# VectorE's order of maximum, mixing and branch operations in a differential attention block

**Trace summary.** The page is one execution under the profiler, slowest core; times in us unless marked ns, Lnnn a source line. Parts: engine busy times, 40 slices in busy tenths (PEclk is TensorE's granted clock), DMA queues, the critical chain, the costliest instruction groups (busy, mean ns, idle before and its releaser), DMA issues.

```text
span 2569.9 us, 32282 instructions
## 1 busy us (share of the span) xinstructions
PE 2546.1 (99%) x12681; PEld 2131.9 (83%) x12681; DVE 1390.9 (54%) x2139; ACT 977.5 (38%) x1254; POOL 77.1 (3%) x61
## 2 busy tenths in 40 slices
PE   8999999999999999999999999999999999999999
PEld 7888888988877888888888888899888778888887
DVE  6887437745355558532368852487342646553323
ACT  4222226544256452222242221356342554422212
POOL 0000002300000000000000000031000000000000
PEclk9999999999999999999999999999999999999999
DMA  8864232223142247322347732232222323242222
GB/s 282 260 227 161 98 115 79 83 70 96 57 115 63 70 147 244 100 98 97 125 145 229 234 120 99 82 101 77 91 83 76 89 66 115 99 131 98 98 88 76
DMA packets 260548, 307.16 MB, mean 120 GB/s; under 512 B 18087, under 2 KB 233515, under 8 KB 260436
## 3 DMA queue, kind: packets, MB, share of 16 engines
q1 hardware_dynamic: 259460, 304.69, 36.9%
q10 hardware_dynamic: 976, 0.89, 0.1%
HBM read 303.44 MB, written 2.45 MB: 119 GB/s over the span
## 4 chain that ended last, share of the span: by engine, by line
PE 96%; DVE 1%; SPq 1%; DMA 1%; ACT 0%; issue 0%
PE psum L651 28%; PE psum L653 28%; PE psum L652 28%; PE psum L923 1%; PE psum L925 1%; PE psum L924 1%; PE psum L1107 1%; PE psum L671 1%; PE psum L1123 1%; PE psum L1087 1%; PE psum L989 1%; PE psum L1005 1%; DMA first_ada_w<-in_w_ada 1%; PE psum L805 1%; PE psum L1070 0%; SPq L575 0%
## 5 line engine op out<-in xcount | busy, mean ns | idle before, releaser
L651 PE MATMUL psum<-u_hi,w_both_hi 128*128 128x512 f32 (+1 forms) x2064 | 793.6, 385 | 0.7 <-DVE u_lo L1873 0.7
L653 PE MATMUL psum<-u_hi,w_both_lo 128*128 128x512 f32 (+1 forms) x2064 | 783.9, 380 | 0.0
L652 PE MATMUL psum<-u_lo,w_both_hi 128*128 128x512 f32 (+1 forms) x2064 | 783.0, 379 | 0.0
L1846 DVE TENSOR_TENSOR w_both_lo<-raw,w_both_hi 128x2048 fp32r<-128x2048 f32 x180 | 413.8, 2299 | 497.9 <-ACT w_both_hi L1307 497.0
L1307 ACT ACTIVATE w_both_hi<-raw 128x2048 fp32r<-128x2048 f32 x180 | 342.2, 1901 | 606.8 <-PE psum L653 606.7
L651 PEld LDWEIGHTS psum<-u_hi,w_both_hi 128*128 128x128 f32 x2064 | 388.3, 188 | 80.3 <-issue 8.4
L653 PEld LDWEIGHTS psum<-u_hi,w_both_lo 128*128 128x128 f32 x2064 | 388.2, 188 | 74.3
L652 PEld LDWEIGHTS psum<-u_lo,w_both_hi 128*128 128x128 f32 x2064 | 388.6, 188 | 70.2
L1839 DVE SCALAR_TENSOR_TENSOR ada_acc<-ada_w,cond,ada_acc 128x256 f32<-128x256 f32 x448 | 217.3, 485 | 16.0
L651 PE MATMUL psum<-w_both_hi,g_hi 128*128 128x512 f32 x576 | 224.1, 389 | 0.0
L652 PE MATMUL psum<-w_both_lo,g_hi 128*128 128x512 f32 x576 | 224.1, 389 | 0.0
(11 more groups left out here) (378 smaller groups left out, 3227.5 us busy)
## 6 DMA issues: line engine op xcount, KB each, us to landing
raw<-in_ffn_w_up SPq DMA_DIRECT2D x88, 1024.0 KB, 5.0
ada_w<-in_w_ada SPq DMA_DIRECT2D x64, 1024.0 KB, 5.0
raw<-in_w_in SPq DMA_DIRECT2D x52, 1024.0 KB, 5.2
raw<-in_ffn_w_down SPq DMA_DIRECT2D x44, 1024.0 KB, 4.9
raw<-in_w_branch SPq DMA_DIRECT2D x12, 1024.0 KB, 5.0
first_ada_w<-in_w_ada SPq DMA_DIRECT2D x8, 1024.0 KB, 13.4
raw<-in_w_out SPq DMA_DIRECT2D x8, 1024.0 KB, 4.9
raw<-in_s_w_glu SPq DMA_DIRECT2D x4, 1024.0 KB, 5.0
```

What stands on the lines that cost most here:

```text
L651: pe.matmul(dst, hi, rhi, start=first, stop=False)
L652: pe.matmul(dst, hi, rlo, start=False, stop=False)
L653: return pe.matmul(dst, lo, rhi, start=False, stop=last)
L1846: v.tensor_tensor(w_lo[s][:, :], raw[s][:, :], w_hi[s][:, :].bitcast(F32), SUB).then_inc(lo_split[s].sem, 1)
```

**Starting point.**

- Median of 3 runs: 2574.06 us (2568.38 to 2574.97)
- Profiled execution, time: 2571.96 us
- Profiled execution, span: 2569.9 us
- TensorE matmul busy: 2546.1 us, 99%
- VectorE busy: 1390.9 us, 54%
- ScalarE busy: 977.5 us, 38%
- Granted TensorE clock, mean: 0.998 of full speed

**Task.**

```python
def hybrid_mixer(u, ...):
    proj = u @ w_in
    (g_q, g_k, g_v, g_r, g_a, d_q, d_k, d_v, s_u, gate_logits) = jnp.split(proj, offsets, axis=-1)
    y_gla = gla_mixer(...)
    y_diff = diff_attention(...)
    y_s5 = s5_mixer(...)
    gates = jax.nn.sigmoid(gate_logits)...
    merged = (gates[:, :, 0] * (y_gla @ w_branch[0])
              + gates[:, :, 1] * (y_diff @ w_branch[1])
              + gates[:, :, 2] * (y_s5 @ w_branch[2]))
    return merged @ w_out

def diff_attention(q, k, v, lam_vecs, lam_init, norm_g, rel_bias):
    for blk in range(L // Q_BLOCK):
        s, e = blk * Q_BLOCK, (blk + 1) * Q_BLOCK
        logits = jnp.einsum('bmqd,bmkd->bmqk', qm[:, :, s:e], km[:, :, :e])
        logits = jnp.where(dist >= 0, logits + bias, -jnp.inf)
        p = jax.nn.softmax(logits, axis=-1).reshape(bsz, DIFF_HEADS, 2, Q_BLOCK, e)
        a = p[:, :, 0] - lam * p[:, :, 1]
        outs.append(jnp.einsum('bhqk,bhkd->bhqd', a, vh[:, :, :e]))
    ...
```

**Modification.** In both layers VectorE takes the maximum of block 0 before it computes the low half of the chunk bg0, where it did so after it. In every block it then does the branch tile of the block before behind the maximum, the mixing and the copy of the mean squares (`head_keep`), and no longer ahead of them. No operation is added, removed or changed in size.

```diff
--- before.py
+++ after.py
@@ -2649,15 +2649,12 @@
                 heads_norm(L, 0)
                 for k in range(4):
                     split_tile(L, YGA, k, yga_lo, yga_hi, gr[:, k, :])
-                split_chunk(L, "bg0")
 
                 v.wait_ge(first_bias_loaded.sem, first_bias_loaded.of(L, 16 * P // BIAS_COPIES))
                 diff_max(L, 0)
+                split_chunk(L, "bg0")
                 for i in range(DIFF_HEADS * TB):
                     hd, qb = divmod(i, TB)
-                    for name, k in BESIDE_DIFF[i - 1] if i else ():
-                        if name[0] == "b":
-                            branch_tile(L, name, k, 4 * int(name[-1]) + k)
                     if i + 1 == TB:
                         v.wait_ge(bias_loaded.sem, bias_loaded.of(L, 16 * P // BIAS_COPIES))
                     if i + 1 < DIFF_HEADS * TB:
@@ -2665,6 +2662,9 @@
                     diff_mix(L, i)
                     if hd and qb == 1:
                         head_keep(L, 4 + hd - 1, 7)
+                    for name, k in BESIDE_DIFF[i - 1] if i else ():
+                        if name[0] == "b":
+                            branch_tile(L, name, k, 4 * int(name[-1]) + k)
                     if i in BESIDE_SPLIT:
                         split_chunk(L, BESIDE_SPLIT[i])
                 split_chunk(L, "gd3")
```

**Forecast.** TensorE was taken to bound the kernel. Removing 5.3 us of stops and 5.0 us of slowed clock gave 10.3 us off 2574.06, 2563.8, rounded up to 2564 us; range 2559 to 2571 us.

**Outcome.** About level: a run takes 0.21% less time than it did.

| | before | after |
|---|---|---|
| Median | 2569.10 us of 10 runs (2568.38 to 2574.97) | 2563.82 us of 10 runs (2563.25 to 2567.35) |
| Profiled execution, time and span | 2571.96 and 2569.9 us | 2566.06 and 2564.3 us |
| TensorE matmul busy | 2546.1 us | 2543.3 us |

The ratio is 0.9979, with a 95% interval of 0.997 to 0.9988. The kernel became 5.3 us faster, 0.21%, in the class within 0.3%. The first three runs of before had a median of 2574.06 us; of all ten, six lie between 2568.38 and 2569.20 us and four between 2571.41 and 2574.97. The kernel after shows the same pattern: six runs between 2563.25 and 2563.88 us, four between 2565.50 and 2567.35 us.

What follows compares the result with a forecast made beforehand.

Steps and rivals of the forecast that it cites:

- the sum: Both layers: 5.3 us of stops plus 5.0 us of clock, 10.3 us taken off 2574.06 us.
- TensorE bounds the kernel, and it stops at one place: Attention: TensorE, busy in nearly all of the span, stops once per layer, at block 1's transposes, 5.3 us over both layers.
- The new order, with the branch operations behind the maximum and the mixing, takes 1.4 us out of the path to the mixing of block 1: VectorE, layer 0: a branch pair of about 1.4 us leaves the path between gg2's low half and block 1's mixing.
- The other 1.3 us go through the first maximum: Block 0's maximum precedes a 2.28 us split; exponential nearly 2 us sooner, then table load and gg2's high half: 1.3 us.
- the term of 5.3 us for the whole stop: TensorE's wait at block 1's transposes was to go entirely in both layers, for 5.3 us.
- The clock falls behind the stop, and full clock gives 5.0 us: Behind both stops, clock 0.68 for 5.30 us and 0.52 for 6.90 us; full clock there would take 5.0 us less.
- The low half of the chunk bg0, now behind the first maximum, is ready at 739.4 us, just in time for its first product near 739.8: Layer 0: pushed back by one maximum to about 739.4, still in time for the first product near 739.8.
- Moved branch operations only come later and cost nothing elsewhere: Other attention blocks: the moved branch operations only come later; their bank is wanted again three blocks on.

**Why the prediction landed on the time and missed the gain.**

The main cause of the measured outcome: TensorE is busy in 99% of the span, and in the attention of each layer it stood still once, for 2.66 us, until VectorE had mixed the probabilities of block 1. The change shortens this stop by 1.80 us per layer (2.66 to 0.85, both layers alike), 3.6 us in all, and TensorE's path loses nothing elsewhere. That is the fixed part of the 5.3 us between the medians (2569.10 and 2563.82). The lowest runs of each kernel, in which it had the least of everything that comes and goes, follow the stops: 2561.40 us with none, 2563.25 with 1.7, 2566.21 and 2566.84 with 4.4, and 2567.22 with 5.3 us of stops. The last is the lowest of 48 runs of the kernel before; the others are the lowest of 5, 10, 11 and 11. In the ten runs of before that were timed for the result the lowest is 2568.38 us.

The prediction said 2564 us and the median is 2563.82. That closeness was luck: it forecast a gain of 10.3 us and 5.3 came, which is 0.21%, where its likeliest class (0.62) was faster by over 0.3%. It started from 2574.06 us, the median of three runs, and over ten runs the same kernel had 2569.10. Two errors of 5 us cancelled. They are partly one thing: in the later runs of the kernel before, every time above 2572 us goes with a mean granted clock of 0.997 or below, so a base near 2574 us probably held falls of the clock that most runs do not have, and the sum took such falls off again. Step by step:

- "TensorE bounds the kernel, and it stops at one place." Right. It was read from the row of TensorE's waits, 5.3 us in two times.
- "The new order, with the branch operations behind the maximum and the mixing, takes 1.4 us out of the path to the mixing of block 1." Right in mechanism and near in size: with the branch operations of block 1 moved alone, the stop went from 2.66 to 1.34 us. Incomplete in one respect: in that run a new stop of 0.84 us came up in block 2, as two branch pairs then stood in a row. The whole change moves the next pair too and avoids it.
- "The other 1.3 us go through the first maximum: the exponential starts nearly 2 us sooner, and with it ScalarE's table load and gg2's high half", the half of a weight chunk for which VectorE waits before its low half and the maximum of block 2. This step failed, and with it the term of 5.3 us for the whole stop. The exponential did start 2.04 us sooner, but the high half only 0.48. The table load for the sigmoid stood right behind the exponential before, at 740.13 with no idle time, and looked as if it followed it whenever that came. In the program a wait for TensorE's tile, an instruction of its own, stands ahead of that load, since the sigmoid behind it carries another wait, and after the change ScalarE idles 1.58 us for that tile and then loads the table. With the first maximum moved alone the stop was 2.18 us, which is 0.48 less. With one sigmoid of one column put ahead of that wait, so that the load ran during it, the stop was gone in both layers and the median was 2561.87 us. The stop would go entirely, said the prediction; 0.85 us per layer are left, 1.7 in all, so its 5.3 us came out as 3.6.
- "The clock falls behind the stop, and full clock gives 5.0 us." The mechanism is right, the size was off, and it was priced as if every run paid it. In the profiled execution of before the mean granted clock was 0.68 and 0.52 of full speed behind the two stops, 0.5 being the lower of its two levels (1.2 and 2.4 GHz). With the same instructions at full clock in the kernel after for comparison, this cost 1.36 and 2.83 us, 4.2 in all and not 5.0. In another execution of the same kernel it fell behind one of the two, for 1.36 us. Over four stops of 2.65 us it fell three times, over two of 2.18 once, over six between 0.84 and 1.34 never. The Trainium skill ("TensorE: Matmul & The Clock Gate", Part 1: The HAM clock gate) says that idling sends TensorE's clock down, and that the moment of a switch, measured there on the way up, varies from run to run; the falls behind stops agree with the first, and stops of equal length and unequal outcome are in keeping with the second on the way down.
- "The low half of the chunk bg0, now behind the first maximum, is ready at 739.4 us, just in time for its first product near 739.8." Right that it is in time; by the clock of before it ends at 739.2 us and the first product with the chunk stands at 740.13, so there was more room. That product starts 0.63 us behind the scores of block 1, before and after, and TensorE waits for no weights there.
- "Moved branch operations only come later and cost nothing elsewhere." Right: the distance between the two kernels on TensorE stays at 0.9 us from block 2 to block 13 of layer 0, and TensorE's list of waits has no new row in the attention.

The medians differ by 1.7 us more than the fixed 3.6; the interval of the ratio reaches from 3.1 to 7.7 us and holds both. Falls of the clock, which the kernel before had in its profiled executions and the one after had none of behind its stops, are the likely rest. The mean granted clock of whole runs speaks for it: the runs in which it was 1.000, rounded to three places, are 5 of 38 before (median 2567.65 us) and 5 of 10 after (median 2563.74 us), and they differ by 3.9 us, near the fixed 3.6. But the two groups were timed in different sets of runs, this mean also holds falls elsewhere, as at the start of the kernel, and how often the clock falls behind the stops was not counted beyond the profiled executions, so the share of 1.7 us is argued and not shown.

**What to carry to other kernels.**

When an operation moves earlier, walk down the engine behind it, and look at each instruction for the wait that stands in front of it in the program, also where the trace shows no idle time: a wait that was already satisfied shows no bracket and becomes the limit as soon as the rest is quicker. A table load can stand behind such a wait though it needs nothing of what is waited for; one column of the function, ahead of the wait, hid the load here. And a cost read in one profiled execution has to be seen in a second one before it is put into the sum, as has the base time.

**What the runs showed of the hardware.**

The switch between exponential and sigmoid cost ScalarE 1.28 us for the load, and the next activation started 1.30 us after the load did (738.06 and 739.36). The Trainium skill ("ScalarE: Activation LUTs", What ACT_TABLE_LOAD costs) gives 1.283 us for the load, which agrees, and a drain of 1.38 us beside it, which does not show here: the load starts 0.01 us behind the end of the exponential's last read. For this kernel the measured 1.30 us counts.

The start of the kernel varies as well. In three profiled executions the granted clock between 25 and 50 us was 0.93 and the first scores of block 0 in layer 0 started between 735.02 and 735.68 us; in the three others it was 1.00 and they started between 732.88 and 733.41 us. That is some 2 us which no change in the attention touches, and it appeared with kernels of either order.
